# Opening of a hybrid layer step: x turned unscaled in row tiles and interleaved with the first unit, 1/rms applied at the copies out of PSUM; value products moved ahead of the S5 output products

**Profile.** How to read it: one execution, slowest core, us unless ns; L and a number is a source line. 1 busy time by engine, 2 the same in 40 slices (tenths; PEclk the granted TensorE clock), 3 DMA queues, 4 the chain that set the end, 5 groups by cost and what they waited for, 6 DMA issues and landing times.

```text
span 921.5 us, 12470 instructions; the slowest of 8 cores (907.8 to 921.5 us)
## 1 busy us (share of the span) xinstructions
PE 864.7 (94%) x4958; PEld 617.8 (67%) x4958; DVE 616.8 (67%) x756; ACT 519.3 (56%) x712; POOL 248.0 (27%) x341
## 2 busy tenths in 40 slices
PE   5899999999999989998899899999899999899995
PEld 5799989887777756665557666666555565555553
DVE  3652223434267499744987888898778787779776
ACT  4551413533463443357867578776767676766664
POOL 0004903683299799980010000000000000000001
PEclk9999999999999999998999799999999999999998
DMA  9763522233322486849799999999999999999992
GB/s 240 131 101 47 69 48 69 70 91 94 106 78 69 93 137 117 144 151 314 254 261 347 336 322 342 343 347 329 346 340 348 331 342 343 327 345 345 335 346 93
DMA packets 62908, 204.86 MB, mean 222 GB/s; under 512 B 17149, under 2 KB 19409, under 8 KB 48690
## 3 DMA queue, kind: packets, MB, share of 16 engines
q1 hardware_dynamic: 59878, 199.86, 72.6%
q0 software_dynamic: 800, 3.09, 1.3%
q10 hardware_dynamic: 2172, 1.12, 0.5%
HBM read 202.21 MB, written 1.83 MB: 221 GB/s over the span
## 4 chain that ended last, share of the span: by engine, by line
PE 67%; DMA 13%; DVE 13%; ACT 3%; issue 3%; POOL 0%; POOLq 0%; DVEq 0%; ACTq 0%
PE psum L1240 25%; PE psum L736 20%; DMA raw<-in_w_down 9%; PE psum L708 4%; DVE lo L1725 4%; PE psum L747 4%; DVE lo L1738 3%; DMA raw<-in_w_gate 3%; DVE conv_acc L1916 2%; PE psum L760 2%; ACT hi L1297 1%; PE psum L1253 1%; PE psum L830 1%; PE psum L819 1%; PE psum L842 1%
## 5 line engine op out<-in xcount | busy, mean ns | idle before, releaser
L1738 DVE TENSOR_TENSOR lo<-raw,hi 128x1024 fp32r<-128x1024 f32 x320 | 359.2, 1167 | 79.7 <-ACT hi L1297 78.6
L1297 ACT ACTIVATE hi<-raw 128x1024 fp32r<-128x1024 f32 x320 | 306.9, 1010 | 126.9 <-PE psum L1240 76.1
L1725 DVE SCALAR_TENSOR_TENSOR lo<-raw,g_col,hi 128x512 fp32r<-128x512 f32 (+1 forms) x96 | 108.1, 1168 | 102.9 <-ACT hi L1281 56.3
L1240 PE MATMUL psum<-hi,ht_hi 128*80 128x512 f32 x352 | 141.1, 401 | 8.5 <-ACT sg L1683 5.2
L736 PE MATMUL psum<-hi,xt_hi 128*128 128x512 f32 x320 | 132.8, 415 | 8.3 <-DVE lo L1725 8.3
L1240 PE MATMUL psum<-hi,ht_lo 128*80 128x512 f32 x352 | 139.8, 397 | 0.0
L1240 PE MATMUL psum<-lo,ht_hi 128*80 128x512 f32 x352 | 139.6, 397 | 0.0
L736 PE MATMUL psum<-hi,xt_lo 128*128 128x512 f32 x320 | 128.0, 400 | 0.0
L736 PE MATMUL psum<-lo,xt_hi 128*128 128x512 f32 x320 | 127.8, 399 | 0.0
L2348 POOL TENSOR_TENSOR xres<-xres,mix 80x512 f32<-80x512 f32 x3 | 4.2, 1406 | 396.9 <-DVE mix L2159 396.9
L736 PEld LDWEIGHTS psum<-hi,xt_hi 128*128 128x128 f32 x320 | 76.2, 238 | 22.2 <-issue 5.8
(11 more groups left out here) (407 smaller groups left out, 1172.8 us busy)
## 6 DMA issues: line engine op xcount, KB each, us to landing
raw<-in_w_down SPq DMA_DIRECT2D x44, 1024.0 KB, 32.6
raw<-in_w_in SPq DMA_DIRECT2D x64, 512.0 KB, 6.5
raw<-in_w_gate SPq DMA_DIRECT2D x32, 1024.0 KB, 26.9
raw<-in_w_up SPq DMA_DIRECT2D x32, 1024.0 KB, 29.2
raw<-in_w_out SPq DMA_DIRECT2D x16, 1024.0 KB, 18.2
raw<-in_w_gate SPq DMA_DIRECT2D x16, 768.0 KB, 27.0
raw<-in_w_up SPq DMA_DIRECT2D x16, 768.0 KB, 25.1
xrow<-in_x_rows SPq DMA_DIRECT2D x4, 1024.0 KB, 11.4
```

Of the source, the lines that this page charges most:

```text
L1240: m = pe.matmul(psum[0:TO, bank + c, :], rows[rp], w[wp][:, 512 * c:512 * (c + 1)], start=(k == 0 and wp == 0 and rp == 0 and (stage != "d ...
L1297: act.activation(hi_of(n)[:, half], raw_of(n)[:, half], ACT.Copy).then_inc(hi_ready, 1)
L1725: m = dve.scalar_tensor_tensor(out=lo_of(n)[:, cols], in0=raw_of(n)[:, cols], scalar=g_col[:, k:k + 1], in1=hi_of(n)[:, cols].bitcast(F32) ...
L1738: dve.tensor_tensor(lo_of(n)[:, half], raw_of(n)[:, half], hi_of(n)[:, half].bitcast(F32), ALU.subtract).then_inc(lo_ready, 1)
```

**Old kernel.**

| what | value |
|---|---|
| time, median of 3 | 924.46 us |
| the profiled execution: its own time | 923.29 us |
| span of its slowest core | 921.5 us (cores: 907.8 to 921.5 us) |
| TensorE busy in the span | 864.7 us (94%) |
| VectorE, ScalarE, GpSimd busy | 616.8, 519.3, 248.0 us |
| TensorE busy, 0 to 10 / 10 to 20 / 20 to 30 / 30 to 40 us | 0.25 / 8.71 / 8.49 / 8.07 us |
| TensorE busy, 40 to 300 us | 259.80 of 260 us |
| TensorE busy, 400 to 425 / 425 to 450 us | 20.41 / 23.80 us |
| DMA share of the span, by slices from 484 us on | nine tenths or more |

**Task.**

```python
hm = rmsnorm(x, g_pre_mix)                  # x: rows x 2048, x / sqrt(mean(x^2) + eps) * g
proj = hm @ w_in                            # q,k | v | og | gates li, lf | u
qk, conv_new = causal_conv(proj[q,k], conv_buf, w_conv, b_conv)
li = proj[li] + b_igate;  lf = log_sigmoid(proj[lf] + b_fgate)
# S5: lambda, B discretised with exp(log_dt); scan over time of B u; y = C s + d u
# mLSTM: s = (q k) * exp(dmat - m); h = (s v + g_inter C0 q) / max(|den|, exp(-m))
out_a = rmsnorm_per_head(h) * g_mh * sigmoid(og)
z = gelu(y);  out_b = z * sigmoid(z @ w_glu + b_glu)
x = x + rmsnorm(concat(out_a, out_b) @ w_out, g_post_mix)
x = x + rmsnorm((silu(hf @ w_gate) * (hf @ w_up)) @ w_down, g_post_ffn)   # hf = rmsnorm(x, g_pre_ffn)
```

**Patch.** x is loaded as four row tiles (rows 4m + t), the first weight unit right behind the first tile. The transposes no longer carry 1/rms (only those of the sample rows do): a quarter of the columns at a time they stand between the tile products of units 0 to 2. 1/rms is computed during unit 1, turned into a row and into columns by small products, and applied where ScalarE and VectorE copy results out of PSUM. The small loads are in two groups, 11 ahead of the loads of units 3 and 4 and 9 behind them; turning the small rows moves behind unit 3. Later, the first half of the old state is turned and the value products are made before the S5 outputs, whose sum z, GELU and GLU weight split move back accordingly on VectorE and ScalarE.

```diff
+TURNS = {(0, i, t): [(i, t + 1)] for t in range(PT - 1) for i in range(2)}
+TURNS[0, 0, PT - 1] = [(0, PT)]
+for _n in (1, 2):
+    for _i in range(2):
+        TURNS[_n, _i, 1] = [(_n + 1, 2 * _i), (_n + 1, 2 * _i + 1)]
+TURN_INDEX = {x: i for i, x in enumerate([(0, 0), (1, 0)] + [x for xs in TURNS.values() for x in xs])}
+X_BANK, X_BEFORE, _last = {}, {}, {}
+for _x, _i in TURN_INDEX.items():
+    X_BANK[_x] = (6, 7, 1)[_i % 3] if _i < 9 else 6 + _x[1] % 2
+    X_BEFORE[_x] = _last.get(X_BANK[_x])
+    _last[X_BANK[_x]] = _i
...
-            for t in range(TT):
-                sp.dma_start(xrow[t][0:ROWS[t], :], x_rows[P * t:P * t + ROWS[t], :]).then_inc(rows_loaded[t], 16)
-            for n in range(RAW1):
+            def early(dst, src):
+                sp.dma_start(dst, src).then_inc(g_loaded, 16)
+
+            for t in range(PT):
+                sp.dma_start(xrow[:, t, :], x_rows[0:SEQ, :].rearrange("(m t) d -> t m d", t=PT)[t]
+                             ).then_inc(rows_loaded[t], 16)
+                if t == 0:
+                    load(0)
+                elif t == 2:
+                    sp.dma_start(xrow_s[:], x_rows[SEQ:T, :]).then_inc(rows_loaded[PT], 16)
+            for n in range(1, RAW1):
...
+            sp.wait_ge(chan_ready, 1)
+            for r, name in ((4, "s5_lam_re"), (5, "s5_lam_im")):
+                early(dis[:, r, :], a[name][0].rearrange("(a g) p -> a (g p)", g=2))
+            early(ldt[:, 0, :], a["s5_log_dt"][0].rearrange("(a g) -> a g", g=2))
+            early(gate_w[:], cols_of(w_in, COL_GATE, 8))
+            early(bgate[0:4, :], a["b_igate"].rearrange("o h -> h o"))
+            early(bgate[32:36, :], a["b_fgate"].rearrange("o h -> h o"))
+            early(m0s[:], a["state_mlstm_m"][0].rearrange("b h -> h b"))
+            for r in range(2):
+                early(s5_io[:, r, :], s5_state[r][0, 0].rearrange("(a g) p -> a (g p)", g=2))
+            for r in range(2):
+                early(b_in[:, r, :, :], s5_b[r][0].rearrange("(a g) p i -> (g p) a i", g=2))
+            load(3)
+            load(4)
+
+            sp.wait_ge(rows_turned, 2)
...
-            def transpose_rows(t):
-
-                pe.wait_ge(diag_ready, t + 1)
-                n = ROWS[t]
-                for q in range(4):
-                    if t >= 2:
-                        pe.wait_ge(tr_lo, 4 * (t - 2) + q + 1)
-                    for k in range(4):
-                        c = 4 * q + k
-                        if t < PT:
-                            m = pe.matmul(psum[:, 4 * (t % 2) + q, P * k:P * k + n], xrow[t][:, P * c:P * (c + 1)],
-                                          diag[:, t, :], start=True, stop=True)
-                        else:
-                            for b in range(2):
-                                m = pe.matmul(psum[64 * b:64 * b + 64, 6, n * c:n * (c + 1)],
-                                              xrow[t][0:n, P * c + 64 * b:P * c + 64 * b + 64], diag[0:n, t, 0:n],
-                                              start=True, stop=True)
-                    if t < PT or q == 3:
-                        m.then_inc(tr_done, 1)
+            def turn_rows_of_x(q, t):
+
+                if X_BEFORE[q, t] is not None:
+                    pe.wait_ge(tr_lo, X_BEFORE[q, t] + 1)
+                if t == PT:
+                    pe.wait_ge(diag_ready, 1)
+                    for c in range(KT):
+                        for b in range(2):
+                            m = pe.matmul(psum[64 * b:64 * b + 64, X_BANK[q, t], DSEQ * c:DSEQ * (c + 1)],
+                                          xrow_s[:, P * c + 64 * b:P * c + 64 * b + 64], diag[:],
+                                          start=True, stop=True)
+                    m.then_inc(tr_done, 1)
+                    return
+                if q == 0:
+                    pe.wait_ge(rows_loaded[t], 16)
+                for k in range(4):
+                    m = pe.transpose(psum[:, X_BANK[q, t], P * k:P * (k + 1)],
+                                     xrow[:, t, P * (4 * q + k):P * (4 * q + k + 1)], ident[:])
+                m.then_inc(tr_done, 1)
...
+                if n < 4 and i == 0:
+                    pe.wait_ge(tr_lo, TURN_INDEX[n, t] + 1)
...
+                for t in range(PT):
+                    pe.matmul(psum[:, 1, 330 + t:331 + t], r_row[:, P * t:P * (t + 1)], ident[0:1, 0:1],
+                              start=True, stop=True)
...
+            def turn_scales():
+
+                pe.wait_ge(diag_ready, 2)
+                for q in range(PT):
+                    m = pe.matmul(psum[0:1, 1, P * q:P * (q + 1)], stat[:, 3, q:q + 1], ident[:],
+                                  start=True, stop=True)
+                m.then_inc(rows_turned, 1)
+
+            def spread_scales():
+
+                pe.wait_ge(s5_state_in, 1)
+                pe.matmul(psum[0:36, 1, :], sel[0:1, 0, 0:36], r_row[:, 0:SEQ], start=True, stop=True
+                          ).then_inc(rows_turned, 1)
...
-            pe.wait_ge(tr_lo, 4 * PT)
-            for n in range(U_S5, U_V):
+            for t in range(PT):
+                for i in range(2):
+                    tile_part(0, i, t, 0, step_rows)
+                    for x in TURNS.get((0, i, t), ()):
+                        turn_rows_of_x(*x)
+            pe.wait_ge(xs_ready, 2)
+            for i in range(2):
+                part_ends(stream_part(0, i, 0), i)
+            for n in range(1, U_V):
                 group = min(n // 4, 2)
                 rows, block = (step_rows, 0) if n < U_KQ else (time_rows, 1)
                 for i in range(2):
@@ -904,25 +959,23 @@
                             m.then_inc(row_tile, 1)
                         if t % 2:
                             side_task(n, 2 * i + t // 2)
-                        if (n, i, t) == (0, 0, 1):
-                            transpose_rows(PT)
-                    if n == 0:
-                        continue
+                        for x in TURNS.get((n, i, t), ()):
+                            turn_rows_of_x(*x)
+                        if (n, i, t) == (2, 1, 1):
+                            turn_scales()
+                        elif (n, i, t) == (3, 0, 1):
+                            spread_scales()
                     if n in (4, U_KQ) and i == 0:
                         pe.wait_ge(srow_ready, group)
                     m = stream_part(n, i, block)
                     if n >= U_KQ:
                         m = some_rows(n, i, 0, psum[0:RQ, 7, :], slice(TQ, T))
                     part_ends(m, i)
-                if n == 0:
-                    pe.wait_ge(xs_ready, 2)
-                    for i in range(2):
-                        part_ends(stream_part(n, i, block), i)
-                if n == 1:
-                    turn_rows()
-                elif n == 2:
+                if n == 2:
                     turn_lambdas()
                     gate_rows()
+                elif n == 3:
+                    turn_rows()
...
             def s5_outputs():
 
                 pe.wait_ge(own_states, 1)
-                pe.wait_ge(og_ready, 2)
                 for k in range(BLOCKS):
-                    out = psum[:, 7 * (k // 4), TO * (k % 4):TO * (k % 4 + 1)]
+                    out = psum[:, k // 4, TO * (k % 4):TO * (k % 4 + 1)]
...
             key_scores()
-            s5_outputs()
             stream_scores()
 
+            def turn_old_state(half, bank):
+                for b in range(H * half, H * (half + 1)):
+                    m = pe.transpose(psum[:, bank, P * (b % 4):P * (b % 4 + 1)], c0_old[:, b, :], ident[:])
+                m.then_inc(c0_turned, 1)
+
             pe.wait_ge(c0_loaded, 16)
-            for b in range(2 * H):
-                if b == H:
-                    pe.wait_ge(z_in, 1)
-                m = pe.transpose(psum[:, 6 + b // 4, P * (b % 4):P * (b % 4 + 1)], c0_old[:, b, :], ident[:])
-            m.then_inc(c0_turned, 1)
+            turn_old_state(0, 0)
 
 
             pe.wait_ge(pt_ready, 1)
...
+            pe.wait_ge(og_ready, 2)
+            turn_old_state(1, 6)
             pe.wait_ge(pt_ready, 2)
             pe.wait_ge(qg_ready, 1)
+            s5_outputs()
             pe.wait_ge(cts_ready, 3)
...
+            x_high(0, 0)
+            hi_half(0, 0)
+            x_high(1, 0)
+            hi_half(0, 1)
+            for t in (1, 2):
+                x_high(0, t)
+                x_high(1, t)
...
-                act.activation(k_row[:, t, :] if group == 2 else u_row[:, :, t], psum[:, V_BANK[t], :],
-                               ACT.Copy).then_inc(row_evac, 1)
+                act.activation(k_row[:, t, :] if group == 2 else u_row[:, :, t], psum[:, V_BANK[t], :], ACT.Copy,
+                               scale=rcol[:, t:t + 1] if group == 2 else stat[:, 3, t:t + 1]).then_inc(row_evac, 1)
...
-            act.wait_ge(unit_done, U_GLU)
-            for c in range(2):
-                act.activation(og[0:TO, 2 * c, :], psum[0:TO, 6 + c, 0:DV], ACT.Sigmoid)
```

(128 more changed lines are left out.)

143 lines of the change are left out of this document (48 added, 95 removed).

**Outcome.** Run time went up by 0.85%.

The changed kernel takes 932.98 us (median of 4 runs, 930.29 to 934.03) against 924.73 us for the kernel before (median of 4): a ratio of 1.0085, 95% interval 1.0072 to 1.0098. It is 8 us slower.

What follows compares the result with a forecast made beforehand. TensorE was taken to set the pace at both places, with VectorE setting it from z and the GLU weight split on. The sum was 924.46 - 4 (opening) - 0.5 (middle) = 920.0 us, range 914 to 926.

Steps and rivals of the forecast that it cites:

- the opening would gain 4 us: Opening: 5 + 2 us taken off, about 2 us for small products and 1 us for waits given back, 4 us net.
- the later half 0.5 us: Around the S5 outputs and GLU: value products put ahead, z and weight split later on VectorE; 0 to 2 us gained, 0.5 counted.
- 1 us for waits between a transpose, its copies and the product: Opening: new waits between a transpose, its two copies and the product reading it give back 1 us.
- all idle and low-clock time of the old opening as saved (5 us): Opening: 33 of 38 us are work, so about 5 us idle or at a low clock are taken off.
- where 2 us were forecast: Opening: with x not scaled first, TensorE can start once the first tile is in, about 2 us earlier.
- The transposes stay at 0.27 us each: Opening: the 64 transposes of four row tiles, 17.19 us at 0.27 us each, stay and are only spread.
- About 2 us for the new small products: Opening: turning and spreading the scales by new small products gives back about 2 us.
- The shift should travel to the end: TensorE is busy without gaps to about 300 us, so the opening's 4 us net should reach the end.
- The named way to the other side: S5 discretisation has less time before TensorE turns its rows, and the stand returns before GLU: 4 us lost, 928 us; slower 0.15.

**Why the prediction was wrong.**

It forecast 920.0 us; the kernel takes 932.98 us. It said that the opening would gain 4 us and the later half 0.5 us.

**The main cause.** Two orders of work put VectorE's results too late for TensorE. The first is in the opening. The transposes of the last quarter of x go through two PSUM banks, and the low-part copies that free these banks stand on VectorE behind the whole S5 discretisation chain. TensorE stands 3.50 us for them at 68 us, and runs at a granted clock of 0.60 right after. With just two of these copies put ahead of the chain's second half, the stand and the low clock go, and the kernel is 5.2 us shorter in the mean span of its cores on the same chip (957.2 to 952.0 us). The second is the later half: with the S5 outputs behind the value products, VectorE idles 7.71 us and then makes z and the first GLU split late; with that half undone alone the kernel is 3.7 us shorter (957.2 to 953.5 us). The changed kernel lost 5.9 us to the kernel before on that chip (957.2 against 951.3 us). With both taken out, on another chip, it is 3.0 us ahead of the kernel before in the mean span (935.2 against 938.1 us), so these two account for the whole of that loss. In the first comparison, where the mean span grew by 8.1 us, they do not account for all: 5.2 us are lost up to unit 4, and 3.0 us in the last stage, whose cause is open.

**"1 us for waits between a transpose, its copies and the product" was the step that failed.** The prediction took all idle and low-clock time of the old opening as saved (5 us) and set 1 us against it. Up to unit 4 the idle time of TensorE rose by 5.2 us instead (14.5 to 19.7 us on the slowest cores), and slow tile products cost 4.7 us more (6.8 against 2.1 us). About half of these 4.7 us is a lower pace: TensorE was busy 2.92 us of the 10 us from 10 to 20 us, and its products of 128 x 512 started 0.43 us apart until 24 us, against 0.24 us later. The other half is a cost that the prediction had no term for: after a group of transposes the first tile product takes 0.60 us instead of 0.40 us, and spreading the transposes makes more such changes. TensorE did start earlier, by 3.7 us (7.64 against 11.29 us) where 2 us were forecast. But the prediction held an engine's early start for a shift of all that follows, without asking when the loads land and in which order the other engines serve it. The second row tile came at 20.4 us, while TensorE had been ready for it since 17.5 us; asking for each tile only when the one before had landed brought it only 2.4 us forward, and took 1.2 us off the end on top of the two copies moved ahead (952.0 to 950.8 us; four runs only).

**The transposes stay at 0.27 us each: wrong, in the kernel's favour.** As products with a diagonal they were two instructions each, 128 for 64 blocks, and took 17.2 us, the lower pace of the first 5 us included; as plain transposes they are 64 instructions and take 9.4 us, lower pace included. At the full pace both start an instruction every 0.11 us, which is 0.22 us for a block against 0.11 us. These 7.8 us of gain were not in the sum, and even with them the opening lost.

**"About 2 us for the new small products" was half the size.** They take 3.93 us. With each made twice, unit 4 comes 4.5 us later in the mean and the key scores 4.9 us, so what is put on TensorE there does travel on.

**"The shift should travel to the end" held, as a loss.** TensorE sets the pace there: from unit 4 to the key scores the kernel takes 305.9 us against 306.4 us before, and the 5.2 us are handed through. The 5.2 us that the two copies give back at unit 4 (111.1 to 105.9 us) are there at the end too (957.2 to 952.0 us).

**The copies got slower, which the prediction did not see.** The tiles now hold every fourth row of x, so the two copies write every fourth element: 1.09 us instead of 0.60 us on ScalarE and 1.08 us instead of 0.68 us on VectorE. The Trainium skill, "SBUF — State Buffer", section "Door 1: The DMA port swizzle", says that accesses which each go to a new 16-byte line pay a penalty; these writes are 16 bytes apart, and the trace agrees in direction. No run here undoes the stride alone, so what it costs the kernel is open.

**The later half: the mechanism was named, its size and sign were not.** The prediction saw that z and its weight split come later on VectorE and still set a gain of 0.5 us, as it counted on the stand of 4.57 us behind the S5 outputs. That stand went away with the opening alone changed and the old order kept, so it was not the new order's to gain; what is left of the new order is its cost of 3.7 us. The two nearly cancel: in the first comparison the stretch from the key scores to the last output product took 86.9 us against 86.5 us, with 3.8 us of stand gone in the mean of the cores. So it is luck that the later half cost next to nothing there.

**The named way to the other side was half right.** It put the danger at the discretisation of S5, and that chain is where the time went; but TensorE did not wait for its result, the lambdas; it waited for the copies queued behind it. Its second half, the stand coming back before the GLU, did not happen.

**What the stand of 4.57 us was.** In the kernel before, exactly one 16 KB packet of the queue that loads program code (q8, kind "instruction") falls into the stand on each of the eight cores, and it ends 1.35 to 1.48 us before the stand does. That queue has 39 packets in the whole run, and TensorE 4958 products and 4958 weight loads. So the stand looks like a wait for TensorE's own code, after 128 short products with their 128 weight loads in 2.4 us (416.2 to 418.7 us), while the DMA engines were full (99% busy with the load queue from 418 to 430 us on the slowest core). In the changed kernel, and in the one with the later half undone, such packets land in this region without such a stand. That the opening's changed number of instructions moved it is argued; no run tests it.

**What the new opening is worth.** With the copies ahead it reaches unit 4 at 105.6 us in the mean, as the kernel before does (105.5 us), so 6.7 us won at the first unit and 7.8 us of cheaper transposes end as nothing gained. The 3.0 us by which the kernel with both costs taken out is ahead arise behind unit 4, and the stand that is gone (3.8 us in the mean) is of that size; this is argued, as the kernel before was profiled on the first chip only.

**Open.** The stage behind the output projection was 3.0 us longer in the first comparison (419.5 against 416.5 us, one execution of each), with no instruction of it changed. Of the four kernels timed together on one other chip (changed, copies ahead, copies ahead with loads in turn, later half undone) it differs by 1.0 us at most.

**What to carry to other kernels.**

When a first stage is cut into tiles so that TensorE can start early, follow each buffer that it will want back: an early start is worth nothing if the copy that frees a bank is queued behind unrelated work on VectorE, and moving two such copies was worth 5.2 us, while the rest of the new opening gained nothing by unit 4. Before moving work behind other work, ask which engine sets the pace after it; a gap on TensorE may be filled while VectorE, which is the bound there, is made to wait. A wait without a named releaser is not a gain to be counted: see first whether it goes by itself, and whether a packet of program code lands in it.

**What the runs showed of the hardware.**

A float32 product of 128 x 128 with a diagonal is two instructions, a transpose of the same block one; either kind starts every 0.11 us at the full pace and every 0.21 us at the lower one. The first tile product after a group of transposes took 0.60 us instead of 0.40 us. After a stand of 3.50 us the granted clock was 0.60 in the next 4 us, at which eight transposes took 2.09 us instead of 1.03 us. The stand cost more than its length: with it gone the gate products started 5.6 us earlier on the slowest core (81.1 to 75.5 us), and 5.4 us earlier in the mean of eight cores on one chip (79.9 to 74.5 us). From 10 to 20 us the opening's loads filled the DMA engines (share 0.99, 296 GB/s); the second tile, asked for at 2.15 us with all the others, landed at 20.4 us, and at 18.0 us when each tile was asked for after the one before had landed. A stand of TensorE of 2.99 to 4.57 us had one 16 KB packet of program code in it on each of eight cores.
